# Three additions to the residual moved within VectorE's order of work, and one squaring within ScalarE's, between a mixer's output projection and a mixture of experts

**Trace summary.** How to read it: one execution, slowest core, us unless ns; L and a number is a source line. 1 busy time by engine, 2 the same in 40 slices (tenths; PEclk the granted TensorE clock), 3 DMA queues, 4 the chain that set the end, 5 groups by cost and what they waited for, 6 DMA issues and landing times. The chain is left out here.

```text
span 3976.8 us, 54747 instructions
## 1 busy us (share of the span) xinstructions
PE 3532.1 (89%) x21607; PEld 2089.1 (53%) x21607; DVE 2600.5 (65%) x4948; ACT 1033.6 (26%) x2769; POOL 1209.4 (30%) x1191
## 2 busy tenths in 40 slices
PE   7998899999998998787777777689999998999998
PEld 5556666888855543333233232355554444458863
DVE  3866535787676676776767665566665667547765
ACT  2432222444323333323323333330000012510000
POOL 1034301545212334333333334132323320014432
PEclk8999999999999999999999999999999999999999
DMA  4157620000048999999999999602113331012233
GB/s 174 43 218 250 226 72 1 11 3 3 3 143 336 412 417 420 420 421 420 420 421 420 420 420 420 257 22 64 51 55 116 148 131 65 1 43 85 91 132 137
DMA packets 184398, 786.68 MB, mean 198 GB/s; under 512 B 13574, under 2 KB 76305, under 8 KB 109136
## 3 DMA queue, kind: packets, MB, share of 16 engines
q0 software_dynamic: 76544, 547.17, 33.4%
q1 hardware_dynamic: 106448, 233.91, 16.8%
q10 hardware_dynamic: 1152, 2.10, 0.1%
HBM read 781.03 MB, written 2.10 MB: 197 GB/s over the span
## 5 line engine op out<-in xcount | busy, mean ns | idle before, releaser
L2706 PE MATMUL bank<-row,dg 128*128 128x512 f32 x1440 | 690.3, 623 | 180.4 <-ACT dg L2807 177.7
L2896 DVE CUSTOM_DVE_ANT_0 row<-row,bank 128x1024 f32<-128x1024 f32 x360 | 439.6, 1221 | 274.7 <-DMA row<-in_experts,idxs 251.3
L2706 PEld LDWEIGHTS bank<-row,dg 128*128 128x128 f32 x1440 | 274.2, 198 | 567.3 <-issue 556.5
L2968 POOL DMA_INDIRECT row<-in_experts,idxs x360 | 348.0, 967 | 587.6 <-PE bank L2706 544.1
L2706 PE MATMUL bank<-wring,dg 128*128 128x512 f32 x608 | 290.0, 619 | 73.7 <-ACT dg L2807 71.0
L104 PE MATMUL bank<-hT,wring 128*128 128x256 f32 (+1 forms) x864 | 287.0, 492 | 3.0 <-ACT sq L898 3.0
L3664 DVE TENSOR_TENSOR pad<-pad,bank 128x256 f32<-128x256 f32 (+2 forms) x396 | 154.1, 412 | 192.3 <-PE bank L104 185.1
L2896 DVE CUSTOM_DVE_ANT_0 wring<-wring,bank 128x1024 f32<-128x1024 f32 x152 | 185.6, 1221 | 122.1 <-DMA wring<-in_experts,idxs 113.9
L2798 ACT ACTIVATE act<-dots 128x2 f32<-128x2 f32 x256 | 51.9, 203 | 796.5 <-DVE dots L2896 790.3
L2968 POOL DMA_INDIRECT wring<-in_experts,idxs x152 | 144.5, 950 | 316.6 <-PE bank L2706 219.8
L2706 PEld LDWEIGHTS bank<-wring,dg 128*128 128x128 f32 x608 | 114.5, 196 | 236.9 <-issue 229.8
(11 more groups left out here) (611 smaller groups left out, 6570.0 us busy)
## 6 DMA issues: line engine op xcount, KB each, us to landing
wring<-in_ada_w SPq DMA_DIRECT2D x64, 1024.0 KB, 6.3
wring<-in_ffn_w_down SPq DMA_DIRECT2D x50, 1024.0 KB, 6.6
wring<-in_ffn_w_up SPq DMA_DIRECT2D x44, 1024.0 KB, 7.6
wring<-in_w_in SPq DMA_DIRECT2D x7, 2048.0 KB, 8.3
wring<-in_peer_w_query SPq DMA_DIRECT2D x8, 1024.0 KB
wring<-in_attn_w_qkv SPq DMA_DIRECT2D x3, 2048.0 KB, 9.0
row<-in_experts,idxs POOLq DMA_INDIRECT x360
wring<-in_ffn_w_down SPq DMA_DIRECT2D x10, 512.0 KB, 4.4
```

The lines of the kernel that those rows point to most:

```text
L2706: ins = e.matmul(ks[half], self.dg[u % 4], self.places[self.slot[u]][:, 1024 + half * 512:1536 + half * 512], start=(x == 0), stop=(x == 127))
L2896: e.tensor_tensor_reduce(row, row, P.pairs[g % 2], 1.0, 0.0, MUL, ADD, self.dots[:, g % 2, x:x + 1]).then_inc(*V.up("pg_dot", j))
L2968: e.indirect_dma_start(self.places[r], None, P.i["experts"], bass.IndirectOffsetOnAxis(ap=idu[:, b, j % 128:j % 128 + 1], axis=0)).then_in ...
```

**Old kernel.**

- time, median of 3 runs: 3982.75 us (3978.6 to 3984.9)
- the profiled execution's own time: 3978.6 us
- its span in the trace: 3976.8 us
- busy: TensorE (PE), VectorE (DVE), ScalarE (ACT), GpSimd (POOL): 3532.1, 2600.5, 1033.6, 1209.4 us
- HBM over the span: 197 GB/s
- 1227 to 1500 us, the first experts: 407 GB/s
- 1500 to 2400 us, experts: 420 GB/s

**Task.**

```python
def peer_ffn(h, w_query, sub_keys, down, up):
    q = (h @ w_query).reshape(B, T, PEER_HEADS, 2, PEER_DKEY // 2)
    s = jnp.einsum('bthpd,hpkd->bthpk', q, sub_keys)
    s_top, i_top = lax.top_k(s, 16)                      # "sixteen"
    cand_s = s_top[..., 0, :, None] + s_top[..., 1, None, :]
    cand_i = i_top[..., 0, :, None] * 128 + i_top[..., 1, None, :]
    best_s, pos = lax.top_k(cand_s, 16)                  # "pairs_of"
    idx = jnp.take_along_axis(cand_i, pos, axis=-1)      # "chosen"
    gate = jax.nn.softmax(best_s, axis=-1)
    # for each token: 8 heads x 16 experts
    act = jax.nn.gelu(jnp.einsum('td,ted->te', h, down[idx]))
    return jnp.einsum('te,ted->td', act * gate, up[idx])

    # in the block
    o = jnp.concatenate([o_gdn, o_rwkv], axis=-1) @ w_out[layer]
    x = x + gt1 * o[:, n_ctx:]
    h = modulate(rms_norm(x, norm2_g[layer]), sh2, sc2)
    x = x + gt2 * peer_ffn(h, ...)
    x = rms_norm(x, final_norm_g)
```

**Patch.** In VectorE's list the loops of `next(choice)` between the additions are replaced by calls of `take(choice, ...)`, and the addition of block 1's second half is moved from behind the whole choice to a place between the calls. In ScalarE's list the squares of block 1 stand ahead of the second pass of queries instead of inside it.

```diff
@@ MixerOut.dv
         choice, f = P.experts.choose(dv, 3, 0), self.first
-        for _ in range(11):
-            next(choice)
+        take(choice, 10)
         self.added(dv, 1, f)
-        for _ in range(3):
-            next(choice)
+        take(choice, 2)
         self.added(dv, 0, f)
+        take(choice, 1)
+        self.added(dv, 1, 1 - f)
         for _ in choice:
             pass
-        self.added(dv, 1, 1 - f)
         self.added(dv, 0, 1 - f)
@@ MixerOut.ac
         x.weigh(ac, 3, 0)
+        self.squares(ac, 1)
         for n in range(8, 16):
             x.query_ac(ac, 0, n)
             if n > 8:
                 x.scores_ac(ac, 0, n - 1)
-            if n == 9:
-                self.squares(ac, 1)
             if n == 10:
                 self.squares(ac, 0)
                 self.root(ac, 2)
```

**Outcome.** Change in run time: +0.79%.

The changed kernel takes 4014.29 us (median of 4 runs, 4010.56 to 4016.08) against 3982.74 us before: a ratio of 1.0079, with an interval of 1.0062 to 1.0095. It is slower by 31.5 us, and the interval spans 24.7 to 37.8 us. The profiled execution took 4007.74 us, its span is 4005.9 us, 29.1 us longer than before; it lies low among the runs, as that of before does.

What follows compares the result with a forecast made beforehand. The prediction took the chain through VectorE's choice, the last product's bank, second scores, last norm and gathers as the bound, with experts filling the DMA engines behind; 29 - 8.5 + 2 = 22.5 us later gave 4005 us, range 3998 to 4012.

Steps and rivals of the forecast that it cites:

- The choice starts only after three additions and the last product is read 29 us later: VectorE: bare calls do nothing, choice runs after the third product's addition (1190.8), last product read at 1228.7, against 1199.3 before.
- The delay reaches TensorE through the bank of the last product: VectorE to TensorE: the addition after the choice frees that bank, so the second-pass scores start near 1229, 29 us later.
- ScalarE's earlier squaring changes nothing: ScalarE: squaring block 1 earlier has no effect, since ScalarE waits for the choice just ahead of it.
- A wait of 8.56 us for query weights goes away, and 2 us are lost again to a later tile: TensorE after the second scores: 8.5 us come back, some 2 us go as a later weight tile meets the first gathers.
- The restarts: TensorE after its idle time: one slow restart, as before too (3.57 us for the first 16 multiplies).
- What starts later is not won back: Steady gathers and experts: a later start stays lost, since the experts keep the DMA engines full (420 GB/s, 1500 to 2400 us).
- The total: Whole kernel: 22.5 us later for the last norm and all that follows, 4005 us; slower given 0.94.
- The rival: VectorE: steps run where the calls stand, choice ends as before, one addition leaves its tail, about 3981 us; no separate chance.

**Why the prediction was wrong in size and right in direction.**

The main cause of the slower time is that no step of the expert choice runs before the third product has been added. `take` is a generator, so a bare call of it builds an object and does nothing. With each of the three calls driven by a loop and all else as in the changed kernel, the time was 3986.38 us against 3985.66 us before (ratio 1.0005, interval 0.9995 to 1.0015); with the bare calls it was 4014.29 us against 3982.74 us (1.0079, 1.0062 to 1.0095). So the loss lies in those calls. No cost of the new order of the additions is shown in the time, though the interval leaves room for up to 6.0 us.

Two names are used below: the second scores are the second half of block 3's scores, which follow the four products of the output projection on TensorE, and the steady gathers are those from the fifth on, which wait for the last norm.

Point by point:

- *The choice starts only after three additions and the last product is read 29 us later.* Right. Counted from the start of the four products, that read moved from 29.97 to 59.94 us and the second scores from 31.04 to 60.68 us, 29.64 us later. VectorE waited 26.89, 5.45 and 5.45 us in front of the three additions.
- *The delay reaches TensorE through the bank of the last product.* Right: with the second scores moved to banks that come free earlier they began 9.4 us sooner and waited for ScalarE instead, and the steady gathers came 7.6 us sooner. It is not the only way: the steady gathers were then still 20.15 us later than in the kernel before, since the last addition came as late as in the changed kernel (59.92 us after the start of the products), and ScalarE's squares and VectorE's norms of the last block wait for it.
- *ScalarE's earlier squaring changes nothing.* Supported: with the squares put back to where they stood before, the second scores began 60.65 us after the four products, against 60.68, and the intervals of the two times overlap.
- *A wait of 8.56 us for query weights goes away, and 2 us are lost again to a later tile.* This is the step that failed. It should have brought back 6.5 us; from the second scores to the steady gathers there are 25.81 us before and 23.91 us after, so 1.9 us came back. The 8.56 us did go, but what comes in their place was mis-sized. The later tile was asked for while three gathers were in flight, took 8.7 us to land, where the others of its buffer took 5.5 to 5.6, and TensorE waited 4.56 us; and TensorE restarted slowly twice, not once. With GpSimd's first gather held until that tile had landed, it landed in 5.6 us, the wait was 1.46 us with no slow restart behind it (16 multiplies in 2.05 us), and the steady gathers came 3.8 us sooner. So 3.8 of the 4.6 us that did not come back hang on that tile and the restart behind it. The other 0.8 us stay open; the first of the two restarts is a candidate, since the later tile is asked for only behind it (at 1237.56), but no run with the late choice took that restart away. The wait of 8.56 us had been of the same kind: its tile was asked for at 1199.90, between the first three gathers (1197.50 to 1200.11), and took 12.7 us to land, against 5.6 us in the changed kernel, where it was asked for long before them. The change did not end the meeting of weights and gathers, it moved it to a later tile.
- *The restarts.* After a stand of 29.48 us TensorE's granted clock was 0.50 over the next query, and 0.50 again behind the wait of 4.56 us; between them, with no stand, it was 1.00. The kernel before has one such restart in this stretch. The rows below are the busy time of PE, PEld, DVE, ACT and POOL in four stretches of the kernel after, then the granted clock, the DMA engines' share and GB/s; in the fourth the clock rises again, so it reads 0.58:

```profile
1232.50:1235.30 2.80, 2.80 (x15) 2.80 (x14) 0.00 (x0) 0.00 (x0) 1.73 (x2) 0.50 0.89 284
1236.00:1241.00 5.00, 5.00 (x47) 5.00 (x46) 2.29 (x3) 3.41 (x9) 0.00 (x0) 1.00 0.98 387
1246.70:1249.60 2.90, 2.90 (x15) 2.90 (x15) 0.34 (x2) 0.00 (x0) 0.00 (x0) 0.50 1.07 404
1250.40:1252.80 2.40, 2.40 (x15) 2.40 (x15) 1.75 (x3) 0.40 (x3) 0.00 (x0) 0.58 0.99 323
```

  The 16 multiplies of a query took 1.95 us at 1.00, and 3.58 and 3.78 us where they began at 0.50. The Trainium skill, "TensorE: Matmul & The Clock Gate", Part 1, has two levels of this clock, 1.2 and 2.4 GHz, and the trace agrees: 0.50 and 1.00.

- *What starts later is not won back.* Right for the change as it stands: 27.74 us at the steady gathers, 27.87 us at the end of the experts, 512 gathers later. That the two agree so closely is partly luck: with ScalarE's squares put back, the steady gathers came 0.8 us later than in the changed kernel and the experts ended 4.5 us later. The reason given, that the experts keep the DMA engines full, fits the first 171 us of the experts in the kernels before and after (403 and 402 GB/s), but TensorE had hardly a gap there either, 167.85 and 168.10 us busy of 171.00 (the columns are those of the rows above):

```profile
1229.00:1400.00 171.00, 167.85 (x475) 85.88 (x476) 113.35 (x264) 54.94 (x179) 58.17 (x62) 1.00 1.01 403
1259.00:1430.00 171.00, 168.10 (x475) 86.05 (x476) 113.62 (x264) 54.72 (x179) 58.46 (x62) 1.00 1.01 402
```

  Which of the two keeps the delay in that stretch was not tested. A sooner start of the steady gathers was in part lost again at TensorE: with the first gather held back, 3.8 us sooner at the fifth gather were 1.0 us at the ninth, where the first expert multiplies took 3.28 us at a granted clock of 0.56, against 1.96 us at 1.00 in the changed kernel.
- *The total.* The forecast was 22.5 us and 4005 us, with 3998 to 4012 us as range, and 4014.29 us lies 2.3 us above it. Of the 9 us between, 4.6 are the step above, and 0.6 the second scores, 29.64 us later and not 29. In the profiled pair 2.0 us more lie ahead of the change: on a stretch where TensorE's list is the same, 32 multiplies took 17.04 us after and 15.43 us before, and 16 others 3.61 and 2.05 us. The 16 stood behind a wait for weights, of 2.12 us after and 2.50 us before, and the granted clock over them was 0.51 and 1.00. That comes and goes between executions, as the same point was reached between 1167.43 and 1175.49 us in six kernels. The rest lies within the scatter of the runs: the interval of the difference, 24.7 to 37.8 us, holds the 27.7 us that the traces put down to the change, and against the 3985.66 us of thirteen further runs of the kernel before the loss is 28.6 us. The range was too narrow on its upper side for that scatter alone.
- *The rival: the steps do run, and the time is about 3981 us.* With the three calls driven by loops the steps did run, and there was no gain (3986.38 us against 3985.66): the third product's addition stands in the middle of the choice there and waits 2.77 us for TensorE, so the last product was read 2.1 us later than before, where the rival would have the choice end at the same time.

**What to carry to other kernels.**

Where a generator stands for the steps of one engine's list, a call that nobody iterates runs none of them, and they all move to the loop that empties the generator later; the timeline shows it at once, as a long wait in front of an instruction that used to come behind them (26.89 us here) and a first step that comes late. When a wait is expected to vanish, look at what will be in flight at the new time: the weight tile that lands in 5.6 us without them took 8.7 us beside three gathers, and each of TensorE's two stands, of 29.48 and 4.56 us, was followed by a slow restart. Compare two traces from a common instruction just ahead of the change, since the stretch in front of it may differ by several us by itself.

**What the runs showed of the hardware.**

A load of 1 MB of query weights on SyncE's queue took 5.5 to 5.6 us into one buffer, and 8.7 us with three gathers from GpSimd's queue in flight beside it; with these gathers held back it was 5.6 us again. In the kernel before, two such loads asked for at 1199.90 and 1203.92, just behind the first gathers, took 12.7 and 11.7 us. The Trainium skill, "DMA: Bandwidth & Descriptors", section "Queues, rings and completion order", says that each DMA engine takes turns between the queues that have work for it, packet by packet; the landing times of this case agree with that, 8.7 us against 5.6. Also unexpected was that starting the gathers beside this load later gained 3.8 us at the steady gathers, of which 1.0 us was left four gathers on.
